# Three Q units to a PSUM bank, and another order of page gathers, in a hybrid SSD and stick-breaking attention step

### What does this kernel compute?

```python
proj = x @ w_in
z, xbc, dt, q, k, v, gates = jnp.split(proj, IN_SPLITS, axis=-1)
xbc, conv_state = causal_dwconv(xbc, conv_prev, conv_w, conv_b)
xs, bm, cm = jnp.split(xbc, [D_INNER, D_INNER + SSM_GROUPS * D_STATE], axis=-1)
# prompt: new keys and values alone; decode: pages of the cache are gathered first
def gather_pages(cache, page_table):
    g = cache[page_table]                 # 16 pages of 128 tokens x 256 floats a sequence
    return g.reshape(page_table.shape[0], page_table.shape[1] * PAGE_SIZE, SB_KV_HEADS, SB_HEAD_DIM)
# sb_decode: logits of q against past and new keys, stick-breaking weights, weighted sum of values
```

### Which lines change?

Q units 0 to 2 share one bank, 3 to 5 the next, 6 and 7 the third; each bank is copied out at once, and TensorE's waits between Q units are gone. The gathers of key pages no longer wait for pieces of the B units. The value pages are gathered two at a time, each pair when another piece of units K+1, V and V+1 is past its fifth step.

```diff
--- before.py
+++ after.py
@@ -88,6 +88,7 @@
 FIRST = KT // 2
 XHALF = 514
 ZEROS = 18
+QB = 3
 RING = 5
 SETS = 2
 MORE = (2 * KT * NT - (UPT + 2 * KT) * W) // (KT * 128)
@@ -412,7 +413,7 @@
                         op = k_step(u, b0, k, n)
                         if n == 2 and k == KT - 1:
                             op.then_inc(s_unit, 1)
-                        elif pages and k == KT - 1:
+                        if pages and k == KT // 2:
                             op.then_inc(s_piece, 1)
                         for f in between:
                             f(KT * n + k)
@@ -482,15 +483,13 @@
                 turn_tokens(xs, 6).then_inc(s_btr, 1)
 
             pe.wait_ge(s_raw, 1)
-            all_tokens(U_B + 2, 3, [lambda i: turn_b(0) if i == 2 * KT + 2 else None], pages=True)
+            all_tokens(U_B + 2, 3, [lambda i: turn_b(0) if i == 2 * KT + 2 else None])
             pe.wait_ge(s_raw, 2)
-            all_tokens(U_B + 3, 0, [lambda i: turn_b(1) if i == 2 * KT else None], pages=True)
+            all_tokens(U_B + 3, 0, [lambda i: turn_b(1) if i == 2 * KT else None])
             pe.wait_ge(s_raw, 3)
             pe.wait_ge(s_xo, 32)
             for n in range(KT):
-                if n >= 3:
-                    pe.wait_ge(s_qev, n - 2)
-                own_tokens(U_Q + n, PS[:, 3 + n % 3, 0:W])
+                own_tokens(U_Q + n, PS[:, 3 + n // QB, W * (n % QB):W * (n % QB) + W])
                 if n == 3:
                     turn_b(2)
 
@@ -523,7 +522,7 @@
             def key_logits(c):
 
                 if c == 0:
-                    pe.wait_ge(s_qev, KT)
+                    pe.wait_ge(s_qev, 3)
                     pe.wait_ge(s_qbd, 4)
                 pe.wait_ge(s_kst, BLOCKS * c + BLOCKS)
                 for jb in range(BLOCKS):
@@ -546,7 +545,7 @@
                     key_logits(1)
 
             all_tokens(U_K, 0, [between_keys])
-            all_tokens(U_K + 1, 3, [lambda i: pe.wait_ge(s_zev, 2) if i == 2 * KT - 1 else None])
+            all_tokens(U_K + 1, 3, [lambda i: pe.wait_ge(s_zev, 2) if i == 2 * KT - 1 else None], pages=True)
             pe.wait_ge(s_kv, 1)
 
             def between_values(i):
@@ -560,9 +559,9 @@
                         op = tr(PS[:, 6, 128 * x:128 * x + 128], zd[:, 128 * x:128 * x + 128], ident)
                     op.then_inc(s_wdT, 1)
 
-            all_tokens(U_V, 0, [between_values])
+            all_tokens(U_V, 0, [between_values], pages=True)
             pe.wait_ge(s_kv, 2)
-            all_tokens(U_V + 1, 3)
+            all_tokens(U_V + 1, 3, pages=True)
             pe.wait_ge(s_wdc, 1)
             pe.wait_ge(s_vpg, 16 * PAGES)
             for x in range(4):
@@ -884,16 +883,18 @@
             act.wait_ge(s_unit, U_B + 4)
             keep_raw(3, 19, 0)
 
-            def keep_q(n):
-                act.wait_ge(s_unit, U_Q + n + 1)
-                nc.scalar.copy(qT[:, n, :], PS[:, 3 + n % 3, 0:W]).then_inc(s_qev, 1)
-
-            for n in range(KT):
-                if n == KT - 1:
-                    conv_silu(3, bown[:, 3, :])
-                keep_q(n)
-                if n in (KT - 3, KT - 1):
-                    split_w(U_K + (n == KT - 1))
+            def keep_q(b):
+
+                lo, hi = QB * b, min(QB * b + QB, KT)
+                act.wait_ge(s_unit, U_Q + hi)
+                nc.scalar.copy(qT[:, lo:hi, :], PS[:, 3 + b, 0:W * (hi - lo)].rearrange("p (n w) -> p n w", w=W)).then_inc(s_qev, 1)
+
+            keep_q(0)
+            keep_q(1)
+            split_w(U_K)
+            conv_silu(3, bown[:, 3, :])
+            keep_q(2)
+            split_w(U_K + 1)
 
             act.wait_ge(s_dtT, 1)
             act.wait_ge(s_cumw, 16)
@@ -1238,7 +1239,7 @@
                live.rearrange("p (c o) -> p c o", o=1).to_broadcast([128, 10, HEADS]), ALU.mult).then_inc(s_tokw, 1)
             copy(dec[:, :, :].rearrange("p a b -> p (a b)"), PS[:, 6, 320:352]).then_inc(s_dec, 1)
 
-            dve.wait_ge(s_qev, KT)
+            dve.wait_ge(s_qev, 3)
             for c in range(2):
                 for k in range(2):
                     copy(qbd[64 * k:64 * k + 64, c, 8 * c + 4 * k:8 * c + 4 * k + 4],
@@ -1564,23 +1565,20 @@
             pool.wait_ge(s_unit, U_DT + 1)
             keep_tail(0, 16)
             pool.wait_ge(s_unit, U_B + 2)
-            key_pages(0)
+            for n in range(3):
+                key_pages(n)
             keep_tail(1, 17)
-            for n in range(2):
-                pool.wait_ge(s_piece, n + 1)
-                key_pages(1 + n)
-            pool.wait_ge(s_unit, U_B + 3)
-            key_pages(3)
+            for n in range(3, 7):
+                key_pages(n)
             keep_tail(2, 18)
-            for n in range(2):
-                pool.wait_ge(s_piece, n + 3)
-                key_pages(4 + 2 * n)
-                key_pages(5 + 2 * n)
+            key_pages(7)
             pool.wait_ge(s_dt, 11)
             pool.dma_start(cum_scr, dtu[:, 0:OWN]).then_inc(s_cumw, 16)
             keep_tail(3, 19)
             pool.wait_ge(s_ktr, 8)
-            load_pages(cache_v, s_vpg)
+            for n in range(8):
+                pool.wait_ge(s_piece, n + 1)
+                load_pages(cache_v, s_vpg, 2 * n, 2 * n + 2)
             for n in range(GROUPS):
                 pool.wait_ge(s_rawc, n + 1)
                 copy(tail[:, 20 + n, :], rawc[:, n, OWN:OWN + NTAIL]).then_inc(s_tail, 1)
```

### What does the profiler show before the change?

The page is one execution under the profiler, slowest core; times in us unless marked ns, Lnnn a source line. Parts: engine busy times, 40 slices in busy tenths (PEclk is TensorE's granted clock), DMA queues, the critical chain, the costliest instruction groups (busy, mean ns, idle before and its releaser), DMA issues.

```text
span 688.7 us, 12735 instructions; the slowest of 8 cores (676.1 to 688.7 us)
## 1 busy us (share of the span) xinstructions
PE 663.2 (96%) x5240; PEld 633.6 (92%) x5240; DVE 359.1 (52%) x553; ACT 305.7 (44%) x532; POOL 235.5 (34%) x328
## 2 busy tenths in 40 slices
PE   6999896899999999999999999999999999999995
PEld 4899886899989999999999999999999999999995
DVE  3469542106888788888888788875102133000013
ACT  3465403115686667777666667775110023110001
POOL 0026217004136646545456646543200122220011
PEclk9999998799999999999999999999999999999998
DMA  8753925106121122222231122227999888888810
GB/s 202 239 148 95 254 94 135 44 1 210 62 77 48 50 82 81 81 75 72 81 81 47 51 81 81 81 73 219 318 362 305 292 294 264 299 293 292 296 69 32
DMA packets 36553, 102.65 MB, mean 149 GB/s; under 512 B 4976, under 2 KB 12688, under 8 KB 36496
## 3 DMA queue, kind: packets, MB, share of 16 engines
q1 hardware_dynamic: 27472, 92.37, 41.4%
q10 hardware_dynamic: 6912, 4.20, 3.0%
q0 software_dynamic: 2112, 5.27, 2.8%
HBM read 98.83 MB, written 2.99 MB: 148 GB/s over the span
## 4 chain that ended last, share of the span: by engine, by line
PE 91%; DMA 3%; DVE 2%; ACT 2%; issue 1%; SPq 0%; DVEq 0%
PE PS L731 29%; PE PS L397 14%; PE PS L398 13%; PE PS L399 12%; PE PS L436 6%; PE PS L442 5%; PE PS L651 4%; PE PS L637 2%; PE PS L620 2%; DMA work<-x 2%; DMA ring<-w 1%; PE PS L600 1%; ACT work L801 1%; PE PS L520 1%; PE PS L602 1%
## 5 line engine op out<-in xcount | busy, mean ns | idle before, releaser
L397 PE MATMUL PS<-xh,wh 128*128 128x342 f32 x576 | 192.2, 334 | 4.0 <-DVE xl L1140 1.8
L398 PE MATMUL PS<-xl,wh 128*128 128x342 f32 x576 | 185.3, 322 | 6.0 <-issue 6.0
L399 PE MATMUL PS<-xh,wl 128*128 128x342 f32 x576 | 185.2, 322 | 0.7 <-issue 0.7
L801 ACT ACTIVATE work<-work 128x1024 f32<-128x1024 f32 (+5 forms) x82 | 77.4, 946 | 128.8 <-DVE work L1360 70.9
L397 PEld LDWEIGHTS PS<-xh,wh 128*128 128x128 f32 x576 | 109.4, 190 | 17.4 <-issue 17.3
L398 PEld LDWEIGHTS PS<-xl,wh 128*128 128x128 f32 x576 | 109.6, 190 | 5.2 <-issue 5.2
L399 PEld LDWEIGHTS PS<-xh,wl 128*128 128x128 f32 x576 | 109.5, 190 | 3.3 <-issue 3.3
L1166 DVE SCALAR_TENSOR_TENSOR xs<-raw,convp_sb,xs 128x1028 f32<-128x1028 f32 x60 | 82.7, 1379 | 2.1
L436 PE MATMUL PS<-xo,ring 128*128 128x129 f32 (+1 forms) x448 | 53.9, 276 | 1.5 <-ACT qT L889 1.5
L1519 DVE SCALAR_TENSOR_TENSOR work<-work,PS 128x129 f32<-128x129 f32 x8 | 2.3, 290 | 101.0 <-PE PS L731 101.0
L436 PEld LDWEIGHTS PS<-xo,ring 128*128 128x128 f32 x448 | 51.9, 191 | 2.1 <-ACT qT L889 1.7
(11 more groups left out here) (233 smaller groups left out, 1147.5 us busy)
## 6 DMA issues: line engine op xcount, KB each, us to landing
ring<-w SPq DMA_DIRECT2D x90, 512.0 KB, 4.9
late<-w SPq DMA_DIRECT2D x72, 512.0 KB, 5.0
work<-x SPq DMA_DIRECT2D x4, 513.0 KB, 10.4
big<-x SPq DMA_DIRECT2D x4, 513.0 KB, 12.7
big<-cum_scr ACTq DMA_DIRECT2D x16, 128.0 KB, 4.2
ring<-w SPq DMA_DIRECT2D x4, 256.0 KB, 7.0
kT_v<-h ACTq DMA_DIRECT2D x16, 64.0 KB, 3.9
hl<-hlast POOLq DMA_DIRECT2D x16, 64.0 KB, 5.0
```

Source lines behind the costliest of these rows:

```text
L397: mm(out, w_hi, hi, start=start, stop=False)
L398: mm(out, w_hi, lo, start=False, stop=False)
L399: return mm(out, w_lo, hi, start=False, stop=stop)
L801: return nc.scalar.activation(out, in_, f, **kw)
```

### How long did it take before?

| | |
|---|---|
| time, median of 3 | 690.35 us (689.85 to 692.14) |
| the profiled execution | 690.89 us, span 688.7 us (core 5, the slowest) |
| spans of cores 0 to 7 | 676.1, 676.7, 678.0, 677.8, 677.8, 688.7, 681.4, 687.6 us |
| TensorE busy | 663.2 us, 96% of the span |
| VectorE, ScalarE, GpSimd busy | 52%, 44%, 34% |
| chain that ended last | TensorE 91%, DMA 3%, issue 1% |
| key gathers issued, core 5 | 41.7 to 72.0 us |
| value gathers issued, core 5 | 101.2 to 120.0 us |
| a 64 KB store from GpSimd's queue | 5.0 us to landing |
| first matmul on the gathered values, core 5 | 150.96 us |

### What was predicted before the run?

The prediction took TensorE, busy 96% of the span, to bound the kernel. Its sum was 690.35 - 10.7 (value stall) - 1.5 (Q wait) + 1 (last pair) = 679.2 us; it forecast 679.5 us, range 676.0 to 690.0 us.

### Did it help?

New time over old: 0.9916, so faster.

The changed kernel takes 684.85 us (median of 5 runs, 683.47 to 685.46) against 690.32 us: a ratio of 0.9916, with a 95% interval of 0.9898 to 0.9934. It is 5.5 us faster, where 11 us had been forecast.

A forecast was written before the change was run, and what follows sets the result against it.

The forecast's parts named there:

- the value stall: Under the 16 back-to-back value gathers, 101 to 121 us, core 5's TensorE stands; pairing them should end it, worth 10.7 us.
- instructions that arrive late behind the gathers' descriptors: Predicted cause of TensorE standing with "issue" as the only reason under the value gathers, 10.7 us in all.
- the wait between Q units: In the Q stage, every core's TensorE stands 1.5 us for ScalarE's copy of a Q bank; dropping it gains 1.5 us.
- the weight load of the first K unit starts earlier by as much: After the Q units: this load waits for a Q unit to end, so it should start 1.5 us earlier.
- The wait behind the last pair of value pages: Before V+1 ends: TensorE may wait up to 2 us for the last pair to land; counted as 1 us lost.
- strongest way to slower: Third and fourth B units: 14 key gathers stall TensorE, about 693 us, or 689.5 us at 10.7 us; slower had 0.12.

### Why was the prediction half right: one stall went, its twin came?

The measured outcome has one main cause: the long unbroken run of GpSimd gathers, under which TensorE on some cores starts its matmuls late for some 12 us (here called the stall), was taken from the value pages and given to the key pages. Pairing the value gathers took 11.9 us off the time (693.0 to 681.2 us, between two kernels that differ in nothing else). Gathering the keys early in a nearly unbroken run of 14 gave 3.7 us back (681.2 to 684.85 us, from two sets of runs in which the kernel before took 690.4 and 690.3 us). With the same early keys gathered mostly in spaced pairs, the kernel took 678.1 us; with as many bytes moved by SyncE and no key gather, 677.3 us. So the key stall costs about 7 us of the time (6.7 to 7.5).

Point by point:

- That the value stall would end, and about what it costs, was read right. The prediction took 10.7 us for it, from the difference between core 5 and core 2; in the changed kernel core 5 runs 116 matmuls from 112 to 130 us instead of 36, and the pairing alone measured 11.9 us.
- The reading of what causes it, instructions that arrive late behind the gathers' descriptors, is not borne out as far as their fetch by DMA goes; what else holds TensorE stays open. Shown is that gathers by GpSimd are needed (SyncE's transfers of as many bytes stall nothing, and neither do GpSimd's own gathers of the same pages with gaps between them) and that a long run of them is: runs of 14 or 16 gathers, 18 us and more, stalled some cores of every kernel that has one, and runs of up to eight, 12 us, stalled none. The Trainium skill ("Runtime: NRT & Kernel Launch", Instruction fetch mechanics) says that an engine's instructions come in blocks of 16 KB, 256 instructions, by a DMA queue. The trace agrees on the size: packets of 16 KB on a queue of kind "instruction", 19.3 us and 127 matmuls with their weight loads apart on core 2. But on core 5 no such packet is on its way from 36.7 to 65.9 us, the stall lies inside that, from 49 to 61.5 us, and the next packet starts 4.5 us after its end; the sound core 2 ran on over the same stretch of matmuls with a packet taken at the same 35.8 us. Nor do the matmuls look like one late block: they come in ones to threes, with gaps of 0.3 to 2.3 us between them, through all of the 12 us.
- The 1.5 us of the wait between Q units was right in the whole change: with one Q unit to a bank again the wait was back at 1.5 us on the four cores of a die that did not stall. On cores 0 to 3 the last matmul of the feed-forward layers starts 1.6 to 3.9 us earlier (665.4 to 666.2 us before, 662.3 to 663.9 us after), more than 1.5 us, as the wait for the first K unit's weights also shrank (0 to 0.8 us before, 0 to 0.3 us after). But the step "the weight load of the first K unit starts earlier by as much" pays only with the keys out of the way. With three Q units to a bank and nothing else changed, that load on core 5 did start earlier (72.7 us against 74.7 us) but took 8.3 us instead of 6.4 us; TensorE waited 2.5 us for it, where it had waited 1.5 us for the bank and 0.9 us for the weights, and the kernel took 693.0 us, no gain at all.
- The wait behind the last pair of value pages, counted as 1 us, did not come: no core waits for it. A gather lands about 3 us after its issue (median 2.9 us on core 0), not 5, and on core 5 the last one is issued 3.7 us before TensorE reads the values (141.7 and 145.4 us).
- The step that failed is the one left out of the sum, a stall under the key gathers. The prediction named the 14 key gathers "nearly back to back" as its strongest way to slower and priced a stall of 10.7 us there at 689.5 us (its sum of 679.2 us and 10.7 us make 689.9 us), but put nothing of it in the likeliest case. The trace has it on four cores, and in all five timed runs two to four cores ended late, the slowest at 681.6 to 683.7 us where the others had 672 to 677 us: 8 to 10 us. The sum of 679.2 us, less the 1 us of a wait that did not come, plus 6.7 to 7.5 us is 684.9 to 685.7 us, and 684.85 us was measured. The time lies inside the range of 676 to 690 us only because that reached up to the case with the stall. The kernel before spoke for it: 16 gathers in a run of 20 us had stalled cores 5 and 7 of eight, and core 6 less, and 14 in a run of 18 us are almost the same run.

### What carries over to other kernels?

When an off-path engine's burst stalls the bounding engine, look for every burst that the change makes, not only for the one that it breaks up, and price each by the one that was measured. In this kernel the indirect gathers from GpSimd did no harm in pairs with gaps (678.1 us), and where the addresses are known, plain transfers from SyncE's queue did as well (677.3 us). And a wait taken out in front of a load pays only if the load then lands earlier: ask what else holds the DMA engines in that stretch.

### What did the runs show of the hardware?

- A run of 14 or 16 GpSimd gathers, most of them one each 1.22 to 1.33 us, slowed TensorE's issue on some cores from 9 to 20 us after its start until 1 to 4 us after its end, with no wait in the profile and no packet of instructions on its way on core 5. In the kernel before, the last 8 key gathers were one run of 12 us, and no core stalled under them.
- Only some cores show it, and within one set of runs they stay much the same: 5 and 7 above all in the changed kernel's five runs, 1 and 3 in the runs of the kernel before beside the experiments. What picks them is not shown. The other cores run the same gathers with 121 matmuls in 18 us.
- With three Q units to a bank alone, and in the whole change with the key gathers put back, eleven cores of sixteen waited 1.8 to 2.6 us for the first K unit's weights. On nine of them the granted clock fell behind the wait (0.91 over 80 to 100 us, as low as 0.72 over 84 to 90 us), so part of the stretch ran at 1.2 GHz; on two, with waits of 2.0 and 2.3 us, and on the five with shorter waits it stayed at 1.00. Where the clock fell, the matmuls behind the wait came 0.28 us apart instead of 0.16 us, so the wait cost more than its own length.
